# Relative-position bias strips of two attentions laid out by the host instead of built on the chip, in a four-block transformer forward pass in fp32

## The chip, the cores and the metric

The kernel runs on one core of one Trainium2 chip. The metric is device time in microseconds (us) of one execution; lower is better. Each kernel is executed several times and its median is given.

## The reference, cut to what matters

A sequence of 256 tokens and 16 meta tokens (272 rows in all), width 1024, goes through four blocks: neighbourhood attention and differential attention, each between two SwiGLU layers; then a pooling and recurrence block with its own feed-forward layers; then a block with window attention and a product-key expert layer. Two of the attentions add a bias that depends only on the distance between key and query, looked up in a table of 32 buckets by 8 heads:

```python
# differential attention, T = 272 keys
bias = rel_table[t5_bucket(key_pos[None, :] - q_pos[:, None])]
logits = einsum('bhsqd,bhskd->bhsqk', q_blk, k) + bias.transpose(2, 0, 1)[None, :, None]
...
# window attention, query block of 128, keys of this block and the one before
dist = qi + BLOCK - kj
bias = rel_bias[t5_bucket_3(jnp.maximum(dist, 0))]
valid = (dist >= 0) & (dist < WINDOW) & (blk * BLOCK - BLOCK + kj >= 0)
scores = jnp.where(valid, scores + bias, -jnp.inf)
```

The bias rows of one head are shifted copies of one vector over distance: 543 distances in the first case, 383 in the second.

## The kernel before, in words

Every matrix product is made to fp32 accuracy from split operands. Weights come from DRAM in units of up to 128 x 1024 fp32 values (512 KB) into a ring of four slots, `raw`. For each unit ScalarE (ACT) writes the leading part `wh` (`act_split`, L372), VectorE (DVE) writes the rest `wl` (`dve_split`, L378), and TensorE (PE) makes three matmuls for each piece (L420 to L422): `wh` by `xh`, `wh` by `xl`, `wl` by `xh`. One unit is 4 x 2 x 3 = 24 matmuls of 272 columns.

The order of everything is written out by hand, engine by engine, with semaphores:

- **SyncE (SP)** only streams the weight units, for all layers in order (`stream_layer`, L362). It issues the load of unit n once unit n-4 has been split by DVE. These loads are queue q1 in the trace.
- **ACT** splits a unit once it has landed and once PE has finished with the unit four before it; its other work is written between the splits. ACT's own queue (q10) carries the constants and biases: twelve small loads at the start (L1266, semaphore `in_const`), the four loads of the neighbourhood attention's bias windows `na_bias` (L1292, 1088 KB each), and what the change is about.
- **DVE** waits for `in_const` before its first instruction on loaded data (L1650), then splits the first four units and goes on with the first norm.
- **GpSimd (POOL)** streams and reduces the `ada` weights beside the middle of the program and gathers expert rows by indirect DMA (queue q0) in its last 700 us.

The biases of the two later attentions are made in five steps. The host sends two one-hot matrices (32 x 543 and 32 x 383), both tables (32 x 8 each) and a mask (8 x 383) with the constants. PE multiplies tables by one-hots (L1462 to L1464); DVE copies the 8 rows out of PSUM and adds the mask (L1658 to L1660) into `relb`, on 8 partitions. After the second norm ACT's queue stores `relb` to a DRAM scratch `rel_scratch`, 128 times over (L1295, `rel_stored`):

```python
act.dma_start(rel_d.rearrange("q h r -> h q r"), relb.unsqueeze(1).to_broadcast([8, P, REL1 + REL3])
              ).then_inc(rel_stored, 16)
```

It is issued right behind the four `na_bias` loads and ahead of `walk(act, L["qkv0"], ...)`, the product that makes queries, keys and values of the neighbourhood attention: 12 blocks of 2 units, 24 units in all. Two skewed reads then take, for partition q, a row that starts q places further left: `dab` (128 x 8 x 416, L1281, issued when the neighbourhood attention is over; needed by the differential attention, which waits for `toep_in`) and `wbias` (128 x 8 x 256, issued after the fourth feed-forward layer; needed by the window attention, `late_in`). `relb`, the one-hots and the mask lie in the space of `dab`, which the neighbourhood attention's second group of heads also writes, so DVE waits there for `rel_stored` (in `dve_na`).

In the product `qkv0` PE turns the value tiles after blocks 2 and 4 (L1480, L1481). The neighbourhood attention `pe_na` begins with its scores (L621); DVE adds the bias windows (L790). The product behind it is `o0` (8 units), then the layer `gu01`.

Of the kernel before, what the change touches and what calls it, by code (L numbers as in the profile page):

```python
# [20 lines left out]
F32 = mybir.dt.float32  # L21
F32R = mybir.dt.float32r
U32 = mybir.dt.uint32
ALU = mybir.AluOpType
# [19 lines left out]
REL1 = 2 * T1 - 1  # L44
REL3 = 3 * P - 1
# [78 lines left out]
def program(nc, dram, out):  # L124
# [43 lines left out]
    tabs = sb("tabs", [BUCKETS, 2, 8])  # L168
# [23 lines left out]
    oneh = late[0:BUCKETS, 0:REL1 + REL3]  # L192
    relb = late[0:8, D:D + REL1 + REL3]
    maskw = late[0:8, 2 * D:2 * D + REL3]
# [33 lines left out]
    rel_ready = sem("rel_ready")  # L228
    rel_copied = sem("rel_copied")
    rel_stored = sem("rel_stored")  # L230
# [543 lines left out]
    def dve_na(v):  # L774

        def logits(p):
            g = p // 4
            i = g // 2
            if p % 4 == 0:
                v.wait_ge(in_bias[g], 16)  # L780
                if g == 1:
                    v.wait_ge(rel_stored, 16)
                if g >= 2:
                    v.wait_ge(pair_copied, turn("rest", g - 2))
# [462 lines left out]
    rel_d = dram["rel_scratch"]  # L1247
    N_CONST = 12
# [3 lines left out]
    def _(act):  # L1252
# [4 lines left out]
            (oneh[:, 0:REL1], dram["oneh1"]), (oneh[:, REL1:], dram["oneh3"]),  # L1257
            (tabs[:, 0, :], dram["t5_rel_bias"]), (tabs[:, 1, :], dram["rel_bias_3"]), (maskw[:], dram["maskw"]),
# [18 lines left out]
        R = REL1 + REL3  # L1277

        def skewed(dst, offset, width):

            return act.dma_start(dst, bass.AP(tensor=rel_d.tensor, offset=offset,  # L1281
                                              ap=[[8 * R - 1, P], [R, 8], [1, width]]))
# [8 lines left out]
        for g in range(NA_GROUPS):  # L1291
            act.dma_start(bias[:, g // 2, 8 * (g % 2):8 * (g % 2) + 8, :],  # L1292
                          dram["na_bias"][:, g // 2, 8 * (g % 2):8 * (g % 2) + 8, :]).then_inc(in_bias[g], 16)
        act.wait_ge(rel_copied, 2)
        act.dma_start(rel_d.rearrange("q h r -> h q r"), relb.unsqueeze(1).to_broadcast([8, P, REL1 + REL3])  # L1295
                      ).then_inc(rel_stored, 16)

# [14 lines left out]
        act.wait_ge(rel_stored, 16)  # L1312
        skewed(dab[:], T1 - 1 - P - META, STRIP).then_inc(toep_in, 16)
# [75 lines left out]
        skewed(wbias, REL1 + P - 1, 2 * P).then_inc(late_in, 16)  # L1389
# [67 lines left out]
    def _(pe):  # L1457
# [4 lines left out]
        pe.matmul(bank[6][0:8, 0:512], tabs[:, 0, :], oneh[:, 0:512], start=True, stop=True)  # L1462
        pe.matmul(bank[7][0:8, 0:REL1 - 512], tabs[:, 0, :], oneh[:, 512:REL1], start=True, stop=True)
        pe.matmul(bank[7][0:8, 128:128 + REL3], tabs[:, 1, :], oneh[:, REL1:], start=True,  # L1464
                  stop=True).then_inc(rel_ready, 1)
# [177 lines left out]
    def _(v):  # L1643
# [13 lines left out]
        v.wait_ge(rel_ready, 1)  # L1657
# [727 lines left out]
```

## Time and profile before

| | before |
|---|---|
| median of 3 runs | 2639.7 us |
| lowest, highest | 2635.54, 2641.02 us |
| profiled execution, its own time | 2634.51 us |
| span of the profiled execution | 2632.8 us |
| granted TensorE clock, mean | 0.911 |
| PE busy | 2264.4 us (86%) |
| weight loads (PEld) busy | 1833.1 us (70%) |
| DVE busy | 1596.0 us (61%) |
| ACT busy | 967.8 us (37%) |
| POOL busy | 754.9 us (29%) |
| moved by DMA | 555.39 MB, mean 211 GB/s |

The span runs from the first to the last record of the profiled execution; what lies around it is 1.7 us. An engine's busy share says how much of the span it works, not whether it sets the end: for that one reads which wait ends last in each stage. A matmul's duration in the trace overlaps its neighbours; the distance between starts is what one costs.

### The profile page before, as it was taken

The numbers are of one execution on the slowest core, as the hardware profiler recorded it, in microseconds if no ns is written. First come the engines' busy times: TensorE is split into PE (matmuls) and PEld (weight loads), VectorE is DVE, ScalarE is ACT, GpSimd is POOL, SyncE is SP. The second block draws the span as 40 slices with busy tenths as digits, with TensorE's granted clock in tenths as the row PEclk, the third lists the DMA queues.
The fourth block names the chain that finished last, engine by engine and source line by source line (L and its number), as shares of the span: only waits on it lengthen the run. The fifth ranks groups of instructions, "written<-read, shape, count | busy, mean of one in ns | idle before, by whom it ended". The sixth has DMA issues, their size and how long they took to land.

```text
span 2632.8 us, 37731 instructions
## 1 busy us (share of the span) xinstructions
PE 2264.4 (86%) x13552; PEld 1833.1 (70%) x13552; DVE 1596.0 (61%) x2965; ACT 967.8 (37%) x1763; POOL 754.9 (29%) x732
## 2 busy tenths in 40 slices
PE   7998888999899898789997899895787787777878
PEld 7998767999899794579986899882673232232323
DVE  4545347654864665677457664566676666676652
ACT  4444253444444334334445453533432112121210
POOL 0000008100810460063000000000037777777774
PEclk9999998999899895689998999995799999999999
DMA  5555635555565460146543356540169999999997
GB/s 178 173 167 180 160 94 177 193 172 172 165 203 171 144 228 1 40 146 204 170 136 113 121 184 190 175 138 17 64 219 407 409 409 408 405 406 398 408 401 293
DMA packets 157152, 555.39 MB, mean 211 GB/s; under 512 B 17440, under 2 KB 22088, under 8 KB 156264
## 3 DMA queue, kind: packets, MB, share of 16 engines
q0 software_dynamic: 80640, 293.64, 28.9%
q1 hardware_dynamic: 70480, 244.87, 28.6%
q10 hardware_dynamic: 5912, 15.33, 2.4%
q8 instruction: 69, 1.13, 0.2%
q14 instruction: 51, 0.42, 0.1%
HBM read 548.93 MB, written 4.84 MB: 210 GB/s over the span
## 4 chain that ended last, share of the span: by engine, by line
PE 61%; DVE 14%; DMA 12%; POOL 6%; issue 4%; ACT 2%; ACTq 0%; DVEq 0%; POOLq 0%
PE psum L420 16%; PE psum L422 16%; PE psum L421 16%; PE psum L1615 6%; DMA space<-in_peer_u,idxs 5%; DMA raw<-in_na_qkv 3%; POOL raw L2221 2%; PE psum L478 2%; POOL space L2212 2%; DMA dab<-in_peer_u,idxs 2%; DVE sq L1210 1%; DVE wl L378 1%; DVE xl L1102 1%; DVE psum L1091 1%; DMA raw<-in_peer_v,idxs 1%
## 5 line engine op out<-in xcount | busy, mean ns | idle before, releaser
L378 DVE TENSOR_TENSOR wl<-raw,wh 128x1024 fp32r<-128x1024 f32 (+1 forms) x475 | 609.6, 1288 | 604.6 <-ACT wh L372 602.8
L420 PE MATMUL psum<-xh,wh 128*128 128x272 f32 (+1 forms) x2760 | 818.2, 296 | 104.4 <-DVE xl L1102 86.4
L422 PE MATMUL psum<-xh,wl 128*128 128x272 f32 (+1 forms) x2760 | 808.8, 293 | 0.0
L421 PE MATMUL psum<-xl,wh 128*128 128x272 f32 (+1 forms) x2760 | 807.5, 293 | 0.0
L372 ACT ACTIVATE wh<-raw 128x1024 fp32r<-128x1024 f32 (+1 forms) x475 | 491.0, 1037 | 528.1 <-PE psum L422 458.4
L420 PEld LDWEIGHTS psum<-xh,wh 128*128 128x128 f32 x2760 | 538.2, 195 | 118.1 <-issue 87.3
L421 PEld LDWEIGHTS psum<-xl,wh 128*128 128x128 f32 x2760 | 539.4, 195 | 0.0
L422 PEld LDWEIGHTS psum<-xh,wl 128*128 128x128 f32 x2760 | 538.9, 195 | 0.0
L1615 PE MATMUL psum<-raw,space 128*128 128x512 f32 x688 | 344.5, 639 | 102.9 <-ACT space L1452 52.8
L2212 POOL DMA_INDIRECT space<-in_peer_u,idxs x160 | 153.6, 960 | 775.3 <-DVE idxs L2014 726.2
L1615 PEld LDWEIGHTS psum<-raw,space 128*128 128x128 f32 x688 | 130.0, 201 | 315.0 <-issue 188.4
L1920 DVE SCALAR_TENSOR_TENSOR sq<-space,psum 128x1024 f32<-128x1024 f32 x160 | 195.1, 1220 | 134.2 <-DMA space<-in_peer_u,idxs 131.2
L420 PE MATMUL psum<-hidh,wh 128*128 128x272 f32 (+1 forms) x960 | 276.1, 288 | 0.0
L422 PE MATMUL psum<-hidh,wl 128*128 128x272 f32 (+1 forms) x960 | 276.0, 287 | 0.0
L421 PE MATMUL psum<-hidl,wh 128*128 128x272 f32 (+1 forms) x960 | 275.2, 287 | 0.0
L2184 POOL TENSOR_TENSOR space<-space,cond 128x1024 f32<-128x1024 f32 x48 | 95.7, 1993 | 503.7 <-PE psum L502 498.8
L1615 PE MATMUL psum<-vt,space 128*128 128x512 f32 x336 | 170.9, 643 | 47.4 <-DMA vt<-in_peer_v,idxs 24.8
L2221 POOL DMA_INDIRECT raw<-in_peer_v,idxs x172 | 161.6, 940 | 70.6 <-issue 40.9
L421 PEld LDWEIGHTS psum<-hidl,wh 128*128 128x128 f32 x960 | 181.8, 189 | 0.0
L422 PEld LDWEIGHTS psum<-hidh,wl 128*128 128x128 f32 x960 | 181.6, 189 | 0.0
L420 PEld LDWEIGHTS psum<-hidh,wh 128*128 128x128 f32 x960 | 181.6, 189 | 0.0
L1920 DVE SCALAR_TENSOR_TENSOR sq<-dab,psum 128x1024 f32<-128x1024 f32 x96 | 117.0, 1220 | 85.8 <-DMA dab<-in_peer_u,idxs 85.8
(277 smaller groups left out, 2261.8 us busy)
## 6 DMA issues: line engine op xcount, KB each, us to landing
raw<-in_gu SPq DMA_DIRECT2D x176, 512.0 KB, 4.0
raw<-in_dn SPq DMA_DIRECT2D x96, 512.0 KB, 4.2
space<-in_ada POOLq DMA_DIRECT2D x48, 512.0 KB, 4.8
raw<-in_up SPq DMA_DIRECT2D x32, 512.0 KB, 3.7
raw<-in_in SPq DMA_DIRECT2D x30, 512.0 KB, 3.7
raw<-in_dn SPq DMA_DIRECT2D x32, 384.0 KB, 3.2
raw<-in_na_qkv SPq DMA_DIRECT2D x24, 512.0 KB, 15.0
raw<-in_da_qkv SPq DMA_DIRECT2D x24, 512.0 KB, 4.7
```

Of the source, the lines that this page charges most:

```text
L372: act.activation(wh[:, n % SLOTS, 0:width], raw[:, n % SLOTS, 0:width], ACT.Copy).then_inc(hi_done, 1)
L378: v.tensor_tensor(wl[:, n % SLOTS, 0:width], raw[:, n % SLOTS, 0:width], wh[:, n % SLOTS, 0:width].bitcast(F32), ALU.subtract).then_inc(sp ...
L420: pe.matmul(dst, wh[:, s, w_], xh_, start=first, stop=False)
L421: pe.matmul(dst, wh[:, s, w_], xl_, start=False, stop=False)
L422: mm = pe.matmul(dst, wl[:, s, w_], xh_, start=False, stop=last)
L478: mm = pe.matmul(bank[4][:, 0:width], ones[:], sq[:, c, 0:width], start=(c == 0), stop=(c == n - 1))
L1091: did(v.reciprocal(bank[5][:, 0:width], bank[5][:, 0:width]))
L1615: mm = pe.matmul(bank[4 * (n // PH) + b][:, :], diag[:, k, :], vrow[g % V_RING][:, b * 512:(b + 1) * 512], start=False, stop=False, skip_g ...
L1920: v.scalar_tensor_tensor(out=junk[g % 2], in0=urow[g % U_RING], scalar=1.0, in1=psum[:, 6:8, :].rearrange("p a b -> p (a b)"), op0=ALU.mul ...
L2184: ins = pool.tensor_tensor(dst, x0, x1, op)
L2212: pool.indirect_dma_start(out=urow[g % U_RING], out_offset=None, in_=dram["peer_u"], in_offset=bass.IndirectOffsetOnAxis(ap=idxs[:, g:g + ...
L2221: pool.indirect_dma_start(out=vrow[g % V_RING], out_offset=None, in_=dram["peer_v"], in_offset=bass.IndirectOffsetOnAxis(ap=idxs[:, g:g + ...
```

## The change

The host computes both strips itself, with the same bucket functions, and sends them as two inputs, `da_bias` (128 x 8 x 416 fp32, 1664 KB) and `wa_bias` (128 x 8 x 256, 1024 KB). Each is loaded by one DMA on ACT's queue at the place in ACT's program where the skewed read was. Gone are five of the twelve constant loads, three (in two PSUM banks) matmul groups, three DVE instructions, the store, the scratch, the semaphores `rel_ready`, `rel_copied`, `rel_stored` and all waits on them.

```diff
-    oneh = late[0:BUCKETS, 0:REL1 + REL3]
-    relb = late[0:8, D:D + REL1 + REL3]
-    maskw = late[0:8, 2 * D:2 * D + REL3]
...
                 v.wait_ge(in_bias[g], 16)
-                if g == 1:
-                    v.wait_ge(rel_stored, 16)
...
-    N_CONST = 12
+    N_CONST = 7
...
             (cols[:], dram["cols"]), (ident[:], dram["ident"]), (halves[:], dram["halves"]),
-            (oneh[:, 0:REL1], dram["oneh1"]), (oneh[:, REL1:], dram["oneh3"]),
-            (tabs[:, 0, :], dram["t5_rel_bias"]), (tabs[:, 1, :], dram["rel_bias_3"]), (maskw[:], dram["maskw"]),
...
-        act.wait_ge(rel_copied, 2)
-        act.dma_start(rel_d.rearrange("q h r -> h q r"), relb.unsqueeze(1).to_broadcast([8, P, REL1 + REL3])
-                      ).then_inc(rel_stored, 16)
...
         act_na(act)
-        act.wait_ge(rel_stored, 16)
-        skewed(dab[:], T1 - 1 - P - META, STRIP).then_inc(toep_in, 16)
+        act.dma_start(dab[:], dram["da_bias"]).then_inc(toep_in, 16)
...
-        skewed(wbias, REL1 + P - 1, 2 * P).then_inc(late_in, 16)
+        act.dma_start(wbias, dram["wa_bias"]).then_inc(late_in, 16)
...
-        pe.matmul(bank[6][0:8, 0:512], tabs[:, 0, :], oneh[:, 0:512], start=True, stop=True)
-        pe.matmul(bank[7][0:8, 0:REL1 - 512], tabs[:, 0, :], oneh[:, 512:REL1], start=True, stop=True)
-        pe.matmul(bank[7][0:8, 128:128 + REL3], tabs[:, 1, :], oneh[:, REL1:], start=True,
-                  stop=True).then_inc(rel_ready, 1)
...
-        v.wait_ge(rel_ready, 1)
-        v.tensor_copy(relb[:, 0:512], bank[6][0:8, 0:512])
-        v.tensor_copy(relb[:, 512:REL1], bank[7][0:8, 0:REL1 - 512]).then_inc(rel_copied, 1)
-        v.tensor_tensor(relb[:, REL1:], bank[7][0:8, 128:128 + REL3], maskw[:], ALU.add).then_inc(rel_copied, 1)
...
+def da_strip(table):
+
+    rel = np.arange(STRIP)[None, :] - P - META - np.arange(P)[:, None]
+    buckets = np.vectorize(t5_bucket_both)(rel)
+    return table[buckets].transpose(0, 2, 1)
...
-    dram["rel_scratch"] = nc.dram_tensor("rel_scratch", (P, 8, REL1 + REL3), F32).ap()
```

How the instructions move on ACT's queue, at the two places where work goes. First the start of the program, before:

```order
L1254 DMA h<-in_xT 128x2176
L1266 DMA cols<-in_cols 128x359
L1266 DMA ident<-in_ident 128x128
L1266 DMA halves<-in_halves 128x128
L1266 DMA dab<-in_oneh 32x543
L1266 DMA dab<-in_oneh 32x383
L1266 DMA tabs<-in_t_rel_bias 32x8
L1266 DMA tabs<-in_rel_bias 32x8
L1266 DMA dab<-in_maskw 8x383
L1266 DMA lamv<-in_da_lambda 128x256
L1266 DMA sinks<-in_sinks 128x8
L1266 DMA iota<-in_iota 128x16
```

and with the change (the line numbers of that kernel are its own):

```order
L1242 DMA h<-in_xT 128x2176
L1252 DMA cols<-in_cols 128x359
L1252 DMA ident<-in_ident 128x128
L1252 DMA halves<-in_halves 128x128
L1252 DMA lamv<-in_da_lambda 128x256
L1252 DMA sinks<-in_sinks 128x8
L1252 DMA iota<-in_iota 128x16
L1252 DMA cond<-in_cols 128x8
```

The load of `cond`, the last constant in both, moves from thirteenth to eighth in the queue. Second, the same queue between the second norm (L1034) and the product `qkv0`, before:

```order
L1034 ACTIVATE xh<-br 128x272 x8
L1292 DMA space<-in_na_bias 128x2176 x4
L1295 DMA rel_scratch<-dab 8x128x926
L372 ACTIVATE wh<-raw 128x1024 x4
L1302 COPY sil<-space 128x512
```

and with the change:

```order
L1023 ACTIVATE xh<-br 128x272 x8
L1272 DMA space<-in_na_bias 128x2176 x4
L363 ACTIVATE wh<-raw 128x1024 x4
L1278 COPY sil<-space 128x512
L363 ACTIVATE wh<-raw 128x1024 x4
```

The store is gone and nothing takes its place; the order of the splits and copies behind it is the same.

## Rows read from the trace of the kernel before

**Rows 1.** The page, the chain that ended last: share of the span by line.
```profile
PE psum L420 16%; PE psum L422 16%; PE psum L421 16%; PE psum L1615 6%; DMA space<-in_peer_u,idxs 5%; DMA raw<-in_na_qkv 3%; POOL raw L2221 2%; PE psum L478 2%; POOL space L2212 2%; DMA dab<-in_peer_u,idxs 2%; DVE sq L1210 1%; DVE wl L378 1%; DVE xl L1102 1%; DVE psum L1091 1%; DMA raw<-in_peer_v,idxs 1%
```

**Rows 2.** DMA issues: count, KB each, median us from issue to landing.
```profile
raw<-in_na_qkv SPq DMA_DIRECT2D x24, 512.0 KB, 15.0
raw<-in_da_qkv SPq DMA_DIRECT2D x24, 512.0 KB, 4.7
space<-in_na_bias ACTq DMA_DIRECT2D x4, 1088.0 KB, 9.1
...
rel_scratch<-dab ACTq DMA_DIRECT2D x1, 3704.0 KB
...
dab<-rel_scratch ACTq DMA_DIRECT2D x1, 1664.0 KB, 9.9
```

**Rows 3.** The chain in order of time, product qkv0: start us, us, what.
```profile
261.15 13.53 DMA raw<-in_na_qkv
274.70 1.07 ACT wh L372
275.80 1.24 DVE wl L378
277.05 20.13 DMA raw<-in_na_qkv
...
321.61 18.22 DMA raw<-in_na_qkv
```

**Rows 4.** Waits of ACT's splits, stretch 264 to 346: us, times, longest.
```profile
ACT wh L372 <- DMA raw<-in_na_qkv: 59.5, 15, 4.7
```

**Rows 5.** The same for stretch 916 to 976, the product qkv1.
```profile
ACT wh L372 <- PE psum L422: 39.2, 20, 2.0
```

**Rows 6.** DMA queues, stretch 266 to 340: packets, MB, share of 16 engines.
```profile
q10 hardware_dynamic: 966, 3.55, 37.9%
```

**Rows 7.** Timeline of PE, product qkv0 and the start of the attention.
```profile
264.60 0.38 PE L1480 MATMUL psum<-ident,space 128*128 128x128 f32 x2
...
265.83 0.38 PE L420 MATMUL psum<-xh,wh 128*128 128x272 f32 x1
...
272.35 0.29 PE L420 MATMUL psum<-xh,wh 128*128 128x272 f32 x1
272.73 0.29 PE L420 MATMUL psum<-xh,wh 128*128 128x272 f32 x1
...
345.22 0.29 PE L422 MATMUL psum<-xh,wl 128*128 128x272 f32 x1
347.62 1.19 PE L621 MATMUL psum<-space 64*128 64x272 f32 x8 [2.11 <-DVE space L1690]
```

**Rows 8.** Timeline of ACT, product qkv0: splits, idle before, releaser.
```profile
262.00 1.06 ACT L372 ACTIVATE wh<-raw 128x1024 fp32r<-128x1024 f32 x1 [1.62 <-DMA raw<-in_na_qkv]
...
269.20 1.06 ACT L372 ACTIVATE wh<-raw 128x1024 fp32r<-128x1024 f32 x1 [2.75 <-DMA raw<-in_na_qkv]
```

**Rows 9.** Timeline of DVE: the first logits of the neighbourhood attention.
```profile
348.61 0.43 DVE L790 CUSTOM_DVE_ANT_0 sq<-psum,space 128x272 f32<-128x272 f32 x1
```

**Rows 10.** The chain in order of time, start of the program.
```profile
7.13 8.12 DMA cond<-in_cols
...
15.65 4.55 DVE wl L378 x4
...
28.19 0.23 PE psum L422
```

**Rows 11.** Timeline of ACT, start of the program.
```profile
12.10 3.88 ACT L372 ACTIVATE wh<-raw 128x1024 fp32r<-128x1024 f32 x4
```

**Rows 12.** DMA queues, stretch 12 to 15: packets, MB, share of 16 engines.
```profile
q10 hardware_dynamic: 757, 0.24, 49.0%
```

**Rows 13.** Waits of ACT's splits, stretch 396 to 432, product o0.
```profile
ACT wh L372 <- PE psum L422: 5.5, 3, 3.4
```

**Rows 14.** DMA queues, stretch 1940 to 2630, the expert layer.
```profile
q0 software_dynamic: 73673, 268.24, 98.7%
```

More of the change, by code:

```diff
@@ L43 @@
 BUCKETS = 32
-REL1 = 2 * T1 - 1
-REL3 = 3 * P - 1
 EPS = 1e-6
@@ L167, in program @@
     iota16 = sb("iota16", [P, TOPK])
-    tabs = sb("tabs", [BUCKETS, 2, 8])
     small = sb("small", [P, 96])
@@ L227, in program @@
     consts_set = sem("consts_set")
-    rel_ready = sem("rel_ready")
-    rel_copied = sem("rel_copied")
-    rel_stored = sem("rel_stored")
     late_in = sem("late_in")
@@ L1245, in _ @@
         sp.wait_ge(stored, 32)
-    rel_d = dram["rel_scratch"]
-    N_CONST = 12
+    N_CONST = 7
     @block.scalar
@@ L1276, in _ @@
         act_leading(act, lambda c: br[:, c, :], lambda c: act.wait_ge(xf_ready, c + 1), T1)
[L1277 to L1282, printed above, removed]
         act_ffn(act, 0, 0)
@@ L2267, in shape_constants @@
     f = np.float32
-    oneh1 = np.zeros((BUCKETS, REL1), f)
-    for n in range(REL1):
-        oneh1[t5_bucket_both(n - (T1 - 1)), n] = 1
-    oneh3 = np.zeros((BUCKETS, REL3), f)
-    maskw = np.full((8, REL3), NEG, f)
-    for n in range(REL3):
-        dist = 2 * P - 1 - n
-        if 0 <= dist < P:
-            maskw[:, n] = 0
-            oneh3[t5_bucket_causal(dist), n] = 1
     halves = np.zeros((P, P), f)
@@ L2282, in shape_constants @@
     invc = np.stack([f(1) / np.minimum(t, w).astype(f) for w in (2, 4, 8, 16)])
-    return {"ident": np.eye(P, dtype=f), "halves": halves, "oneh1": oneh1, "oneh3": oneh3,
-            "maskw": maskw, "invc": invc, "iota16": np.arange(TOPK, dtype=f)}
+    return {"ident": np.eye(P, dtype=f), "halves": halves, "invc": invc, "iota16": np.arange(TOPK, dtype=f)}
 def blocks_of(w, cols=BLOCK):
@@ L2315, in na_windows, with wa_strip @@
     return out.transpose(1, 0, 2, 3)
+def da_strip(table):
+    rel = np.arange(STRIP)[None, :] - P - META - np.arange(P)[:, None]
+    buckets = np.vectorize(t5_bucket_both)(rel)
+    return table[buckets].transpose(0, 2, 1)
+def wa_strip(table):
+    dist = P + np.arange(P)[:, None] - np.arange(2 * P)[None, :]
+    inside = (dist >= 0) & (dist < P)
+    buckets = np.vectorize(t5_bucket_causal)(np.where(inside, dist, 0))
+    return np.where(inside[:, None, :], table[buckets].transpose(0, 2, 1), np.float32(NEG))
 def lay_out(a):
@@ L2365, in lay_out @@
     d["sinks_3"] = a["sinks_3"]
-    d["t5_rel_bias"], d["rel_bias_3"] = a["t5_rel_bias"], a["rel_bias_3"]
+    d["da_bias"], d["wa_bias"] = da_strip(a["t5_rel_bias"]), wa_strip(a["rel_bias_3"])
     d["peer_u"], d["peer_v"] = a["peer_u_3"][0], a["peer_v_3"][0]
```

## The prediction

> **What bounds the kernel now.** I read the chain of work that ended last first. It is mostly matmuls, and among the waits for data one line stands out that is neither the expert layer's gathers nor arithmetic: loads of the weights of `qkv0`, 3% of the span [rows 1]. The DMA issues tell why that line is odd: the 24 units of `qkv0` took a median of 15.0 us from issue to landing, the 24 equal units of `qkv1` 4.7 us [rows 2]. Something slows memory traffic during `qkv0` alone. In the chain by time this is a run of DMA waits of 13.53, then 20.13 to 18.22 us, with one split by ACT and one by DVE between each pair [rows 3]. The view of waits says the same by stretch: between 264 and 346 us ACT's splits waited 59.5 us for weights, in 15 of its units [rows 4]; in the same product of the next block, between 916 and 976 us, they waited for PE only [rows 5]. So `qkv1` is bound by PE, `qkv0` by DMA.
>
> What else moves then is ACT's queue: the 4 x 1088 KB of `na_bias` and behind them the store to the scratch, 3704 KB [rows 2]. Between 266 and 340 us queue q10 moved 3.55 MB, which is nearly all of the store's 3.79 MB, and its packets took 37.9% of 16 engines' time [rows 6], that is 6 of 16 engines' whole time for 48 GB/s. The store reads 8 partitions only, and it lasts as long as the slow landings do. That is the resource the change gives back.
>
> **Term 1, the product `qkv0`.** I replay it without the store. Up to 264.60 us PE was not yet late: that is when the first turning of values begins, after 6 of 24 units, and it ends at 265.83 [rows 7], so it takes 1.23 us. From there 18 units and a second turning remain. At full clock three matmuls take 0.38 us (272.35 to 272.73; more exactly 0.378 between neighbouring starts [rows 7]), so a unit of 24 takes 3.02 us. PE would end at 265.83 + 18 x 3.02 + 1.23 = 321.4 us. It ended at about 345.35 (last start 345.22 plus one spacing [rows 7]). Behind it the last unit in the ring must be split before the attention's first logits: 1.07 us on ACT, 1.24 us on DVE [rows 3] and 0.2 us of handing over, so the logits could start at 323.9 us; they started at 348.61 [rows 9]. **Gain 24.7 us.**
>
> Will weights keep up in those 18 units? A unit's load is issued after the split of the unit four before, so it may take 4 x 3.02 - 1.07 - 1.24 = 9.8 us without stopping PE. While `na_bias` is moving this is not met: the splits at 262.00 and 269.20 us waited for weights [rows 8]. But the second is only 0.35 us later than PE would have allowed (one unit of PE, 3.02 us, after 265.83 us), and PE has up to four split units before it. Once both `na_bias` and the store are gone, nothing but weights is left on the queues, and the landing to compare is 4.7 us [rows 2], where the `ada` stream runs beside it. Bounds: if the queue behind `na_bias` cost PE one whole unit, the gain is 21.7; if the hand-over at the end shrinks to nothing, 24.9.
>
> Here the Trainium skill has a rule on the store itself (SBUF — State Buffer, Door 1: The DMA port swizzle): a transfer is as fast as the number of the 16 ports that its partitions reach, and partitions 0 to 7 reach two of them. By it the store alone would last about 70 us (an estimate from that page's 436 GB/s over 16 ports), whatever else moves, and no place in the program would make it quick. The trace agrees in size: 3.55 MB took the 74 us between 266 and 340 us [rows 6].
>
> **Term 2, the start.** DVE's first work on data waits for the last of the constants: the chain has 8.12 us for `cond`, then four splits, 4.55 us [rows 10]. That load is issued five places earlier now. How much earlier it lands is not shown. The most is the issue's own advance and what ACT allows: its first split ends at 12.10 + 3.88/4 = 13.1 us [rows 11], the four splits of DVE now begin at 15.65, so at most 2.5 us. The least is nothing, if the engines are busy with other bytes. I take the nearest row: between 12 and 15 us queue q10 had 49.0% of the engines for 0.24 MB [rows 12]; the five loads are 0.13 MB of such small rows, so 0.13/0.24 x 0.49 x 3 = **0.8 us**. The three matmul groups lie in DVE's splitting time, and the three copies of DVE lie behind PE's first products (the chain is on PE at 28.19 us [rows 10]): both cost nothing now, so they give nothing.
>
> **Term 3, the two strip loads.** They keep their places and sizes, but their rows become long (13 KB and 8 KB a partition instead of 1.7 and 1 KB). The read of `dab` took 9.9 us [rows 2] and is needed only by the differential attention of the next block; during it and after it no split waited for a load, only for PE [rows 13]. I take 0. If that cover is gone, the price is one late unit of `gu01`, at most the load's own 9.9 us less the 9.8 us of slack: nothing again, up to 3 us if it meets the `ada` loads badly.
>
> A rule that speaks against the change (DMA: Bandwidth & Descriptors, Queues, rings and completion order, of the Trainium skill): a DMA engine takes turns between queues by whole packets. Longer rows on ACT's queue could then take a larger part of each turn from the weights beside them. By it `o0` or `gu01` could lose a few us, the 3 us above; no row here shows rows of that length beside those weights.
>
> **Sum.** 24.7 + 0.8 + 0 = 25.5 us. The profiled execution took 2634.5 us, so the same execution would take 2609.0 us. It is 5.2 us under the median of the runs shown (2639.7), so against the median I say **2614.2 us**. All that follows `qkv0` (the `ada` stream too, which starts at the end of the attention's logits) waits for semaphores and not for a time, so it shifts as a whole.
>
> **Rivals.**
>
> *The stage stays bound by DMA in part.* `na_bias` comes first in the queue, and the waits began while it was moving [rows 8]; if the backlog it leaves is what delays PE, half of term 1 is lost: 2627 us. Against it: the lateness was only 0.35 us at 269.20 us, and the landings of 20 us come long after `na_bias` is over. Chance 0.06.
>
> *The gain is given back.* Something later would have to wait for what used to be ready early, or the change's loads must land where PE waits. I find no wait between `qkv0` and the end that hangs on a time rather than on work. It would give about 2638 us. Chance 0.03.
>
> *Slower.* Place: the expert layer at the end. Its gathers keep the DMA engines full for 690 us: 98.7% of their time for 268.24 MB [rows 14]. The inputs in DRAM change (a scratch goes, two inputs come), so the two expert tables can lie at other addresses. Price: 6.9 us for each per cent of rate. It decides from 25.5/6.9 = 3.7% on; at 5% the time is 2639.7 - 25.5 + 34.5 = 2649 us. Against it: 268.24 MB in 690 us is 389 GB/s with random rows all over the tables, and random rows have no layout to lose. Chance 0.02.
>
> *The change doesn't do what it says.* The store is off the queue for certain by the order of instructions; I leave it no chance of its own.
>
> **How the numbers follow.** The forecast has 0.89, the rivals 0.06, 0.03 and 0.02. This kernel's measurement can tell about 0.2%, 5.3 us, from no change. Faster by more than that: forecast and first rival, 0.95. Within: the gain given back, 0.03. Slower: 0.02. Range: the best is 24.9 + 2.5 = 27.4 us of gain, the worst of the forecast 21.7 + 0 - 3 = 18.7 us, that is 2612.3 to 2621.0 against the median; the profiled execution, 5.2 us under that median, shows how far one execution can lie under it, so the low end goes down to 2606; the high end I set at 2622. That leaves out the rivals and little else.
>
> **What would show it.** In the changed profile: the median landing of `in_na_qkv` falls from 15.0 to about 5 or 6 us; the splits of ACT in `qkv0` wait for PE and not for DMA after about 20 us of it; the line of `in_na_qkv` leaves the chain; the first logits (L790 before) start at about 323 us; DVE's first split at about 14.8 us instead of 15.6; from there to the end all distances are the old ones. It is wrong if landings in `qkv0` stay over 10 us after `na_bias` is in (then the store was not the cause), if PE stops in the first third of `qkv0`, or if the expert layer's GB/s fall.

## The result, and the profile after

| | before | with the change |
|---|---|---|
| median | 2645.19 us (11 runs) | 2623.8 us (11 runs) |
| lowest, highest | 2635.54, 2656.33 us | 2615.93, 2625.23 us |
| profiled execution | 2634.51 us | 2624.61 us |
| its span | 2632.8 us | 2622.9 us |
| PE busy | 2264.4 us | 2263.6 us |
| moved by DMA | 555.39 MB | 551.47 MB |

The change makes the kernel faster: the ratio is 0.9922, 95% interval 0.9903 to 0.9941, and the medians differ by 21.4 us. Forecast were 25.5 us and a time of 2614.2 us, range 2606 to 2622. The measured time lies outside that range, 1.8 us above its upper end and 9.6 us above the forecast. Of these 9.6 us, 5.5 are the starting point (before has a median of 2645.19 us over 11 runs, where the forecast had 2639.7 us of three) and 4.1 are gain that did not come. The two profiled executions differ by 9.9 us only, so there the miss is 15.6 us.

The line numbers of the changed kernel: splits L363 (ACT) and L369 (DVE), the three matmuls L411 to L413, first logits of the neighbourhood attention L779. In the kernels of the experiments they are up to seven higher.

**The product `qkv0`** went as forecast. The DMA issues on the page of the changed kernel answer [rows 2]:

```profile
raw<-in_na_qkv SPq DMA_DIRECT2D x24, 512.0 KB, 3.9
raw<-in_da_qkv SPq DMA_DIRECT2D x24, 512.0 KB, 4.4
```

The 24 units of `qkv0` land in 3.9 us instead of 15.0, as quick as those of `qkv1`. The waits of the changed kernel from 264 to 321 us (us, times, longest) answer [rows 4]:

```profile
ACT wh L363 <- PE psum L413: 35.6, 18, 3.3
```

ACT's splits wait for PE only; no wait on a weight is left. The queues from 266 to 316 us answer [rows 6] (packets, MB, share of 16 engines):

```profile
q1 hardware_dynamic: 2228, 8.09, 49.7%
q8 instruction: 3, 0.05, 0.4%
q14 instruction: 2, 0.02, 0.1%
```

ACT's queue q10, 37.9% before, moves nothing. PE's timeline at the end of the product, which answers [rows 7]:

```profile
320.87 0.29 PE L413 MATMUL psum<-xh,wl 128*128 128x272 f32 x1
321.81 1.19 PE L612 MATMUL psum<-space 64*128 64x272 f32 x8 [0.66 <-DVE space L1657]
```

and DVE's, at the start of the program and at the first logits, which answers [rows 9] and [rows 10]:

```profile
13.72 0.23 DVE L1621 CUSTOM_DVE_ANT_0 lamv<-lamv 128x64 f32<-128x64 f32 x1 [12.57 <-DMA cond<-in_cols]
...
14.02 4.63 DVE L369 TENSOR_TENSOR wl<-raw,wh 128x1024 fp32r<-128x1024 f32 x4
...
323.49 0.43 DVE L779 CUSTOM_DVE_ANT_0 sq<-psum,space 128x272 f32<-128x272 f32 x1
```

The first logits start at 323.49 us instead of 348.61, so 25.1 us are gained up to here, against 25.5 forecast. From here on they are given back. The same four instructions of ACT, by its timeline: the last evacuation of the neighbourhood attention, the second piece of the norm before layer `gu11`, the norm's squares after that layer's down product, and a copy shortly before the expert layer. Before:

```profile
396.44 0.60 ACT L772 ACTIVATE xh<-psum 128x512 fp32r<-128x512 f32 x1 [1.53 <-PE psum L664]
...
1156.38 0.43 ACT L1034 ACTIVATE xh<-br 128x272 fp32r<-128x272 f32 x1 [2.27 <-DVE br L1115]
...
1360.18 0.78 ACT L1022 ACTIVATE sq<-br 128x272 f32<-128x272 f32 x2 [1.64 <-DVE br L1176]
...
1930.51 0.37 ACT L1422 COPY space<-psum 128x256 f32<-128x256 f32 x1 [1.05 <-PE psum L422]
```

and with the change:

```profile
380.06 0.60 ACT L763 ACTIVATE xh<-psum 128x512 fp32r<-128x512 f32 x1 [1.53 <-PE psum L655]
...
1140.34 0.43 ACT L1023 ACTIVATE xh<-br 128x272 fp32r<-128x272 f32 x1 [2.27 <-DVE br L1104]
...
1347.82 0.78 ACT L1011 ACTIVATE sq<-br 128x272 f32<-128x272 f32 x2 [1.64 <-DVE br L1165]
...
1920.97 0.37 ACT L1397 COPY space<-psum 128x256 f32<-128x256 f32 x1 [1.05 <-PE psum L413]
```

The lead is 25.1 us at the first logits, 16.4 at the end of the neighbourhood attention, 16.0 before `gu11`, 12.4 behind it, 9.5 before the expert layer, 9.9 at the end. So 8.7 us go in the neighbourhood attention, 3.7 in `gu11`, 2.8 between it and the expert layer. The first has its reason in the granted clock. Windows of the changed kernel there (us, busy time of PE, PEld, DVE, ACT, POOL with counts, PEclk, DMA share, GB/s):

```profile
320.00:324.00 4.00, 2.84 (x50) 2.09 (x48) 3.23 (x7) 2.34 (x2) 0.00 (x0) 1.00 0.55 175
324.00:328.00 4.00, 1.71 (x10) 1.17 (x11) 3.03 (x14) 2.80 (x10) 0.00 (x0) 0.94 0.37 133
328.00:332.00 4.00, 4.00 (x19) 2.97 (x18) 0.81 (x4) 2.60 (x10) 0.00 (x0) 0.50 0.00 0
...
340.00:344.00 4.00, 4.00 (x17) 2.97 (x16) 0.93 (x5) 1.73 (x6) 0.00 (x0) 0.50 0.00 0
...
348.00:352.00 4.00, 4.00 (x33) 3.16 (x32) 1.98 (x10) 2.77 (x9) 0.00 (x0) 1.00 0.00 0
```

After a window in which PE had been busy for 1.71 of 4.00 us, the clock is 0.50 (1.2 GHz of 2.4) for some 20 us, and PE, busy all the time by its records, does 17 to 19 matmuls in each stretch of 4 us from 328 to 344 us, instead of 33. The same place in the profile of before:

```profile
344.00:348.00 4.00, 1.89 (x16) 1.63 (x17) 4.00 (x6) 2.46 (x3) 0.00 (x0) 1.00 0.82 239
...
352.00:356.00 4.00, 4.00 (x24) 2.56 (x24) 1.62 (x8) 3.11 (x11) 0.00 (x0) 0.75 0.08 29
356.00:360.00 4.00, 4.00 (x32) 3.00 (x31) 1.65 (x9) 3.58 (x14) 0.00 (x0) 1.00 0.00 0
```

Here the clock falls too, but it is back before 356 us: it is low for 3.4 us in all (0.82 between 348 and 352 us, 0.75 in the next 4 us). Whether that belongs to the change or to the execution the experiments must say.

### The profile page after: what moved, and what is told of

Same layout as the page of the kernel before. It is cut to its first block, busy times and chain, and to the rows that moved or that the text cites. A ratio compares the mean times of both kernels' runs of the same rounds, so it can differ in the third digit from the quotient of the medians.

```text
span 2622.9 us, 37710 instructions
## 1 busy us (share of the span) xinstructions
PE 2263.6 (86%) x13546; PEld 1832.2 (70%) x13546; DVE 1593.2 (61%) x2962; ACT 968.2 (37%) x1763; POOL 756.2 (29%) x732
## 2 busy tenths in 40 slices
DMA packets 154120, 551.47 MB, mean 210 GB/s; under 512 B 17296, under 2 KB 19856, under 8 KB 152976
## 4 chain that ended last, share of the span: by engine, by line
PE 63%; DVE 15%; DMA 10%; POOL 6%; issue 4%; ACT 2%; ACTq 0%; DVEq 0%; POOLq 0%
PE psum L411 17%; PE psum L413 17%; PE psum L412 17%; DMA space<-in_peer_u,idxs 6%; PE psum L1586 5%; POOL raw L2188 2%; POOL space L2179 2%; PE psum L469 2%; DMA raw<-in_peer_v,idxs 2%; DVE sq L1199 1%; DVE xl L1091 1%; DVE psum L1080 1%; DVE h L1129 1%; PE psum L549 1%; POOL vt L2188 1%
## 5 line engine op out<-in xcount | busy, mean ns | idle before, releaser
L369 DVE TENSOR_TENSOR wl<-raw,wh 128x1024 fp32r<-128x1024 f32 (+1 forms) x475 | 605.8, 1279 | 586.7 <-ACT wh L363 584.7
L411 PE MATMUL psum<-xh,wh 128*128 128x272 f32 (+1 forms) x2760 | 815.0, 295 | 94.2 <-DVE xl L1091 88.2
L413 PE MATMUL psum<-xh,wl 128*128 128x272 f32 (+1 forms) x2760 | 806.3, 292 | 0.0
L363 ACT ACTIVATE wh<-raw 128x1024 fp32r<-128x1024 f32 (+1 forms) x475 | 491.0, 1037 | 504.6 <-PE psum L413 502.6
L411 PEld LDWEIGHTS psum<-xh,wh 128*128 128x128 f32 x2760 | 535.5, 194 | 106.5 <-issue 88.7
L413 PEld LDWEIGHTS psum<-xh,wl 128*128 128x128 f32 x2760 | 535.9, 194 | 0.0
L411 PE MATMUL psum<-hidh,wh 128*128 128x272 f32 (+1 forms) x960 | 276.1, 288 | 0.0
L413 PE MATMUL psum<-hidh,wl 128*128 128x272 f32 (+1 forms) x960 | 276.0, 288 | 0.0
L413 PEld LDWEIGHTS psum<-hidh,wl 128*128 128x128 f32 x960 | 181.6, 189 | 0.0
L411 PEld LDWEIGHTS psum<-hidh,wh 128*128 128x128 f32 x960 | 181.6, 189 | 0.0
L1586 PEld LDWEIGHTS psum<-vt,space 128*128 128x128 f32 x336 | 63.1, 200 | 151.8 <-issue 85.4
```

The lines of the kernel that those rows point to most:

```text
L363: act.activation(wh[:, n % SLOTS, 0:width], raw[:, n % SLOTS, 0:width], ACT.Copy).then_inc(hi_done, 1)
L369: v.tensor_tensor(wl[:, n % SLOTS, 0:width], raw[:, n % SLOTS, 0:width], wh[:, n % SLOTS, 0:width].bitcast(F32), ALU.subtract).then_inc(sp ...
L411: pe.matmul(dst, wh[:, s, w_], xh_, start=first, stop=False)
L413: mm = pe.matmul(dst, wl[:, s, w_], xh_, start=False, stop=last)
L1586: mm = pe.matmul(bank[4 * (n // PH) + b][:, :], diag[:, k, :], vrow[g % V_RING][:, b * 512:(b + 1) * 512], start=False, stop=False, skip_g ...
```

## The experiments

Each was compared with before on the same chip; medians of before were 2644.04 to 2646.86 us in these comparisons (11 to 27 runs each), with single runs from 2631.59 to 2657.95 us.

**Both kernels again, unchanged (e1, e2).**

> The changed kernel unchanged, a second profiled execution. Theory A (the neighbourhood attention's length depends on how long TensorE's clock is at the low level in it, which differs from execution to execution): the stretch from its first logits to the start of the product o0 is 47 to 56 us long, about 48 where the low level lasts 3.4 us and 56 where it lasts 20, and the execution's time moves with it. Theory B (the change itself makes the attention slow, by 8 us): the stretch is 56 us again, with the low level at the same place. Ratio to the kernel before by both 0.990 to 0.994.

> The kernel before unchanged, a second profiled execution. Theory A: its attention too can be 48 or 56 us long, and the first profile (2634.5 us, the shortest of all its executions) was a lucky one; this one lies nearer 2645 us. Theory B: the attention is 48 us long again. In both the landings in qkv0 are 15 us in the median and the first logits start at about 348.6 us. Ratio 1.000.

e1: 2622.92 us, ratio 0.9908 (0.9872 to 0.9943). Its profile has the low clock as long as the first one of the change, 20.5 us (in stretches of 4 us from 324 us on, 0.68, four times 0.50, then 0.76), and an attention of 55.9 us. e2: 2642.72 us, ratio 0.9996 (0.9973 to 1.0019). Windows of e2, the kernel before:

```profile
352.00:356.00 4.00, 4.00 (x18) 2.38 (x14) 1.62 (x8) 2.56 (x9) 0.00 (x0) 0.50 0.17 65
...
376.00:380.00 4.00, 4.00 (x19) 3.01 (x17) 0.81 (x4) 1.75 (x6) 0.00 (x0) 0.50 0.00 0
```

The kernel before has the low clock as well, here until about 380 us; its span is 2642.7 us, 9.9 us above the profile that I predicted from. So two executions of one kernel had it for 3.4 and for 30.7 us: in the kernel before, its length belongs to the execution, and the profile that I predicted from was one of the short ones. That the change does not favour the long ones is not shown by these profiles; the next experiments bear on it.

**The store put back, from 8 partitions and from 128 (e3, e4).** In both the changed kernel stores 3704 KB of zeros at the old place, with the old waits of ACT and DVE on it; the content is not used.

```diff
+        act.dma_start(dram["rel_scratch"].rearrange("q h r -> h q r"),
+                      late[0:8, D:D + 926].unsqueeze(1).to_broadcast([8, P, 926])).then_inc(rel_stored, 16)
```

and in e4 `dram["rel_scratch"]` from `late[:, D:D + 926].unsqueeze(1).to_broadcast([P, 8, 926])`.

> The changed kernel with only a store put back: 3704 KB, from 8 partitions, on ACT's queue behind na_bias, as before (of zeros, into a scratch that nothing reads; with DVE's and ACT's old waits on it). Theory of the prediction (the store is the whole of term 1): landings in qkv0 15 us in the median, first logits about 23 us later than with the change, at 346.6 us, ratio to before about 0.999. Rival (na_bias or something else is the cause): first logits stay at 323.5 us.

> The same store of 3704 KB, but from 128 partitions instead of 8. If the few partitions make the store slow (two ports of 16, as the Trainium skill has it in SBUF — State Buffer, Door 1), it is over in about 10 us at the 390 GB/s seen while na_bias moved, landings in qkv0 stay near 4 us but for the first ones, and the first logits start 0 to 8 us later than with the change (323.5 us). Rival (writing 3704 KB to DRAM in 3.7 KB rows is slow whatever the source): 70 us of slow landings again, first logits at about 346 us.

e3: 2655.7 us, ratio 1.0033 (1.0008 to 1.0057). e4: 2624.27 us, ratio 0.9918 (0.9891 to 0.9945). A DMA issue of e3 from 246 to 345 us, and its queue q10 from 266 us on, when only the store is left in it:

```profile
raw<-in_na_qkv SPq DMA_DIRECT2D x16, 512.0 KB, 19.6
...
q10 hardware_dynamic: 930, 3.42, 34.3%
```

and its waits from 264 to 346 us:

```profile
ACT wh L365 <- DMA raw<-in_na_qkv: 59.9, 15, 5.4
```

The issues of e4 from 246 to 345 us, and its q10 from 266 to 294 us, again the store alone:

```profile
raw<-in_na_qkv SPq DMA_DIRECT2D x16, 512.0 KB, 6.8
...
rel_scratch<-dab ACTq DMA_DIRECT2D x1, 3704.0 KB, 32.5
...
q10 hardware_dynamic: 794, 2.88, 25.4%
```

and its waits:

```profile
ACT wh L365 <- PE psum L415: 34.5, 18, 3.3
ACT wh L365 <- DMA raw<-in_na_qkv: 1.5, 1, 1.5
```

From 8 partitions ACT's splits wait 59.9 us for weights, as before (59.5, [rows 4]); the first logits are at 350.48 us. From 128 partitions the same bytes are in DRAM 32.5 us after their issue (I had expected 10), and the first logits start at 322.61 us, no later than without a store. So the store costs its time by being read from 8 partitions, not by its bytes and not because it writes to DRAM. The Trainium skill (SBUF — State Buffer, Door 1: The DMA port swizzle) says that a transfer's rate goes by how many of the 16 ports its partitions reach. The trace agrees: 8 partitions moved 3.42 MB of q10 between 266 and 345 us, 43 GB/s, and by the two rows of q10 one packet took 0.47 us from 8 partitions and 0.14 us from 128 (share times 16 engines times the stretch, divided by the packets). By the packets' records, though, e3 also never had more than 8 packets of the store under way at once, and e4 up to 16. The two runs change both together, so how much is the slower packet and how much the smaller number stays open. A version that computes the rows on 128 partitions and stores them from there was not tried.

Put back, the store costs more than its removal gained: e3's median is 31.9 us above the change, and its first logits are 27.0 us later, where 23 were expected. The rest is behind them: in its profile the low clock of the neighbourhood attention lasts 41 us, from 352 us on, and the stop described below is there. Why its first logits are 1.9 us later than those of before, I can't say; in e6, too, whose filler comes only behind them, they are at 350.63 us.

**A filler for PE in its gap (e5, e6).** In the changed kernel PE waits 2.09 us for ACT behind the first scores; in the kernel before it waits 2.11 us for DVE ahead of them [rows 7] and 1.41 us for ACT behind them. 14 matmuls of 272 columns into a free bank, nobody reads them, fill the gap behind the scores; e5 has them on the change, e6 on before.

```diff
         pe.wait_ge(values_spread, 2)
+        for _ in range(14):
+            pe.matmul(bank[5][:, 0:T1], xh[:, 0, 0:P], xh[:, 1, :], start=True, stop=True)
```

> The changed kernel with 14 idle matmuls of 272 columns (results never read) on TensorE in the gap between the scores and the first turning of the neighbourhood attention, about 1.8 us of work where TensorE stood idle for 2.1 us. Theory A (low clock in the attention, set off by that gap, is what took back 8 us): the granted clock stays at 1.00 from 316 to 360 us, the stretch from first logits to o0 is about 46 to 48 us, the profiled span is 2612 to 2616 us, ratio to the kernel before 0.988 to 0.990. Theory B (the attention is slow for another reason, as waits for copies of ACT): same clock trouble or not, the stretch stays near 56 us and the ratio at 0.992.

> The same 14 idle matmuls in the kernel before. Theory A: its attention too is 46 to 48 us long every time, its longest executions (2650 and over) go, ratio 0.996 to 0.998; and against e5, where the clock is alike in both, the change is worth 22 to 26 us, as my sum had it. Theory B: ratio 1.000 or a little over, and e5 and e6 are 20 us apart as the two kernels are.

e5: 2615.36 us, ratio 0.9897 (0.9867 to 0.9927). e6: 2637.16 us (2631.89 to 2642.01), ratio 0.9975 (0.9953 to 0.9997). Windows of e5:

```profile
324.00:328.00 4.00, 3.19 (x23) 2.28 (x22) 2.93 (x14) 2.90 (x10) 0.00 (x0) 1.00 0.40 131
328.00:332.00 4.00, 4.00 (x32) 3.07 (x31) 1.62 (x8) 3.29 (x12) 0.00 (x0) 1.00 0.00 0
```

PE is busy 3.19 us of that window instead of 1.71, and the clock stays at 1.00. In the eight profiles with the filler (e5, e6, e8, e10 to e14) it is low for at most 3 us of this attention, and the executions of before around 2655 us are gone in e6's ten runs. That the long stretch of low clock comes from the gap is thus shown; so is the price, 8.4 us of the changed kernel's median (2623.8 - 2615.36; 7.3 if each is set against before of its own comparison) and 6.9 us of before's (2644.04 in that comparison - 2637.16). Since both pay about alike, this takes next to nothing from the change's gain by medians; it is the two single profiles that differ in it by 8.7 us. The gap makes the long stretch possible and not certain: e4, without a filler, had the low clock for 3.4 us only, and its profile took 2615.81 us.

**Where the rest goes: the stop in `gu11` (e7, e9 to e14).** The waits of PE from 1156 to 1360 us in the changed kernel show a line that before does not have:

```profile
PE psum L411 <- DVE wl L369: 1.9, 1, 1.9
```

The windows of the changed kernel there:

```profile
1192.00:1196.00 4.00, 2.12 (x12) 1.90 (x11) 4.00 (x2) 0.00 (x0) 3.64 (x3) 0.82 0.19 56
1196.00:1200.00 4.00, 4.00 (x27) 4.00 (x26) 2.68 (x4) 1.53 (x3) 2.40 (x2) 0.76 0.72 225
```

The stop is 1.9 us. Behind it the clock is at 1.2 GHz for 3.4 us, in which PE does what it would do in half the time, so 1.7 us more are lost: together 3.6 of the 3.7 us. In e14 below the same stop leaves the clock at 1.00, and there `gu11` loses only 2.1 us.

The profiles of e1, e3, e4, e5 and e8 were alike in the stop, e2 and e6 without it. These two and before load twelve constants, the others seven. Tried in turn:

*e7* loads the five small inputs again (as zeros where they are no longer computed with; nothing uses them), on the change.

```diff
+            (oneh[:, 0:543], dram["oneh1"]), (oneh[:, 543:], dram["oneh3"]),
+            (tabs[:, 0, :], dram["t5_rel_bias"]), (tabs[:, 1, :], dram["rel_bias_3"]), (maskw[:], dram["maskw"]),
```

> The changed kernel with the five small constant loads put back on ACT's queue (nothing reads them). Prices term 2 alone: DVE's first split goes from 14.0 back to 15.6 us, and the program behind it is 1.6 to 2.0 us later; if term 2 were 0.8 us as predicted, it starts at 14.8. Ratio to before 0.992 to 0.994.

2621.75 us, ratio 0.992 (0.9891 to 0.9949). DVE's timeline of e7:

```profile
15.53 2.36 DVE L372 TENSOR_TENSOR wl<-raw,wh 128x1024 fp32r<-128x1024 f32 x2
...
325.00 0.43 DVE L782 CUSTOM_DVE_ANT_0 sq<-psum,space 128x272 f32<-128x272 f32 x1
```

With the start of before, its first logits are 23.6 us ahead of before and 1.5 us behind the change. And PE's stop in `gu11` is gone. *e10* is e7 with the filler:

> e5 and e7 together: 14 idle matmuls at the head of the neighbourhood attention, and the twelve constant loads. If the two effects add, the attention is 46 to 48 us long, gu11 has no stop, and against e5 it loses 1.6 us at the start and gains 3.6 us in gu11: 2 us under e5, ratio to the kernel before 0.988 to 0.990. If the stop in gu11 comes from the phase between GpSimd's reductions and VectorE's splits, it may appear or not: then the time is within 2 us of e5 on either side.

2611.47 us (2609.58 to 2612.47), ratio 0.9875 (0.9846 to 0.9904), 3.9 us under e5 although DVE's first split is 1.4 us later (15.44 us against 14.09) and the first logits 0.5 us later (323.88 against 323.39). The two profiles of twelve constants thus put the first logits 1.1 us apart, and what the later start costs there can't be read from one of them. *e9* only allocates the tile `tabs` again (addresses), *e11* is e5 with a `memset` of 1.31 us on DVE that puts its first split at 15.61 us (the later start), *e12* is e5 with the five inputs in DRAM, not loaded (their placement):

> The changed kernel with only the tile of the two tables (64 bytes a partition) allocated again, unused. All five profiles so far with seven constants and without that tile lose 3.6 us between the norm ahead of the layer gu11 and its end (one stop of TensorE of 1.9 us and 3.4 us at the low clock behind it); the profiles with the tile (before, and the changed kernel with twelve constants) do not. If the addresses of the tiles behind it decide, the stop is gone here, and the kernel is 3.6 us faster than the change, ratio to before 0.989 to 0.991; if the phase set at the start of the program decides (the constants come 1.6 us earlier), the stop stays.

> e5 (seven constants, filler in the neighbourhood attention) with a memset of about 1.6 us on VectorE ahead of its first split: the start is as late as with twelve constants, but no load and no input comes back. e9 has ruled out the address of the tiles for the stop in gu11. If the phase set at the start decides, the stop is gone as in e10: TensorE waits for no split in gu11, and the kernel takes 2610 to 2613 us, 3 to 4 us under e5 although it starts later. If something else of the twelve constants decides (where the inputs lie in DRAM), the stop stays and the kernel takes 2616 to 2618 us.

> The filler kernel on the change (seven constants loaded), with the five old inputs (both one-hots, both tables, the mask; about 130 KB) present in DRAM again, in their old places of the list of inputs, but not loaded. Where the inputs lie in DRAM is so that of the kernel with the filler and twelve constants; the instructions are those of the filler kernel. It tells apart why the up product of layer gu11 has one stop of PE of 1.9 us at about 1190 us in every profile with seven constants and in none with twelve. If the placement of the later inputs decides: the stop is gone, the drift after 1156 us is under 0.5 us, and the profile takes about 2611 us, the median 2611 to 2613. If it is something of the loads themselves at the start: the stop of 1.9 us and the low clock behind it stay, profile about 2612 to 2616, median 2615 to 2618. First logits at about 323.5 us, low clock in the neighbourhood attention under 3 us, by both.

e9 2618.49 us (four runs, 2614.6 to 2626.95), e11 2617.24 (the median of five runs, 2615.55 to 2618.84; a sixth took 4199.94 us, for which I have no reason), e12 2616.46 (2615.13 to 2617.98): the stop of 1.9 us is in all three profiles. Three guesses of mine fell with them. What was left came from reading the place itself. Timelines of POOL and of DVE with the change:

```profile
1185.89 1.91 POOL L2151 TENSOR_TENSOR space<-space,cond 128x1024 f32<-128x1024 f32 x1
...
1185.54 3.35 DVE L369 TENSOR_TENSOR wl<-raw,wh 128x1024 fp32r<-128x1024 f32 x1 [1.67 <-ACT wh L363]
1188.82 2.44 DVE L1161 TENSOR_TENSOR hidl<-sil,hidh 128x272 f32 x2
```

and in e7:

```profile
1186.64 2.50 POOL L2156 TENSOR_TENSOR space<-space,cond 128x1024 f32<-128x1024 f32 x1
...
1186.17 1.22 DVE L372 TENSOR_TENSOR wl<-raw,wh 128x1024 fp32r<-128x1024 f32 x1 [1.55 <-ACT wh L366]
```

One of two nearly simultaneous operations is stretched: POOL's from 1.91 to 2.50 us in e7, DVE's from 1.22 to 3.35 us in the change, where PE then waits for it. The split came 0.12 us later there against what goes before (1.67 us of idle time instead of 1.55). The Trainium skill (SBUF — State Buffer, SBUF: two separate sides) calls the port pair that DVE and GpSimd share an exclusive lock, for which the loser "fully blocks". The trace agrees in size, 1.22 + 1.91 = 3.13 of the 3.35 us. It also says that whoever starts first gets the pair; by the records DVE started first in both kernels, by 0.35 us where it lost and by 0.47 us where it won (0.36 and 0.48 us in e14 and e13 below). By the recorded starts, then, the rule fails where DVE lost.

The 0.12 us lie between two instructions of ACT ahead of the split, in a loop over the units. The five loads make ACT's program five instructions longer, which was the next thing to try. *e13* has five copies of one column into an unused tile before `qkv0` instead, where ACT waits for PE, *e14* the same five behind `gu11`; both are built on e5.

```diff
+        for k in range(5):
+            act.copy(spare[:, k:k + 1], cols[:, 0:1])
         walk(act, L["qkv0"], act_split, None, values_out, unroll=True)
```

> The filler kernel on the change, with five tiny copies (one column each, into an unused tile) in ACT's program right before the product qkv0, where ACT waits for PE. They move every later instruction of ACT five places on, just as the five constant loads of before do, and change nothing at the start. In the seven-constant profile the first difference ahead of the stop in gu11 is a pause of 0.12 us between two of ACT's instructions in the loop over the units of the gate product; DVE's split so meets POOL's multiplication at another moment and takes 3.35 us instead of 1.22 us. Theory (where ACT's instructions lie decides): the pause and PE's stop of 1.9 us are gone, the first split there takes 1.2 us, the profile takes about 2611 us, the median 2611 to 2613. Rival (something the constant loads do at the start decides): the stop stays, the median 2615 to 2618.

> The same five copies and the same unused tile, but placed behind layer gu11 (right before the product in2). Every instruction of ACT up to the end of gu11 keeps its place. Theory (where ACT's instructions lie decides): PE's stop of 1.9 us in gu11 stays, as in the other profiles with seven constants, median 2615 to 2618. If the stop is gone here too, it is the tile or chance and not the place of the instructions.

e13: 2611.3 us (2608.75 to 2614.2), ratio 0.9858 (0.9834 to 0.9882). e14: 2616.94 us (2612.17 to 2620.18), ratio 0.9877 (0.9853 to 0.9902). ACT's and then DVE's timeline of e13:

```profile
1175.14 0.78 ACT L1073 ACTIVATE hidh<-sil 128x272 f32 x2 [5.34 <-DVE sil L1155]
...
1176.90 1.23 DVE L370 TENSOR_TENSOR wl<-raw,wh 128x1024 fp32r<-128x1024 f32 x1 [1.55 <-ACT wh L364]
```

and of e14:

```profile
1175.10 0.91 ACT L1073 ACTIVATE hidh<-sil 128x272 f32 x2 [5.33 <-DVE sil L1155]
...
1176.98 3.35 DVE L370 TENSOR_TENSOR wl<-raw,wh 128x1024 fp32r<-128x1024 f32 x1 [1.67 <-ACT wh L364]
```

The pair of `hidh` takes 0.78 us in the one and 0.91 in the other, and PE's stop of 1.9 us is there only in e14. Five instructions of ACT, some 900 us ahead, that compute nothing of use decide 5.6 us of the median. The other kernels with the filler agree: those with the stop have medians of 2615.36 (e5), 2617.24 (e11), 2616.46 (e12) and 2616.94 us (e14), those without 2611.47 (e10) and 2611.3 us (e13). A later start alone does not do it: e11's first split is as late as e7's (15.61 and 15.53 us), and its stop stays.

The loss behind `gu11` goes with the stop as well. Between the same two instructions of ACT as above (1360.18 and 1930.51 us before) the change loses 2.8 us, and the profiles of e1, e4, e9, e11 and e12 lose 2.8 to 3.1, those of e3 and e14 6.0 and 5.8; e5, with the stop, loses only 0.3, and e2, e6, e7, e10 and e13, all without it, lose nothing (all within 0.2 us). In the change it goes at two places, each with a longer low clock than before: 1.0 us up to 1477 us (granted 0.76 from 1464 to 1477.5, against 0.87 from 1476 to 1489 before) and 1.4 us between 1687 and 1704 us (0.93 from 1679 to 1705, against 1.00 from 1690 to 1715). What links it to the stop is not shown. From before `gu11` to the expert layer these profiles with the stop lose 3.9 us (e5) to 8.1 us (e3), the change 6.5.

**Filler in the two later attentions (e8).** Four extra matmuls of 256 columns ahead of each wait for probabilities in the differential and window attention, with e5's filler.

```diff
-            pe.wait_ge(p_ready, att0["pe"] + n + 1)
             if n >= 2:
                 pe.wait_ge(pt_copied, att0["pe"] + n - 1)
+            for _ in range(4):
+                pe.matmul(bank[4 + n % 2][:, 0:SEQ], xh[:, 0, 0:P], xh[:, 1, 0:SEQ], start=True, stop=True)
+            pe.wait_ge(p_ready, att0["pe"] + n + 1)
```

> e5 with, in addition, 4 idle matmuls of 256 columns ahead of each item's wait in the differential and the window attention, where the granted clock was 0.50 for 102 and 72 us. If the low clock costs time there, each item of the differential attention (4.0 us apart now) comes 0.5 to 1 us sooner and the kernel gains 12 to 24 us more; if the items are bound by the round trip through DVE and ACT, the idle matmuls only add their own time, 24 x 0.5 us.

2629.62 us (2628.34 to 2634.7), ratio 0.9943 (0.992 to 0.9966), 14.3 us over e5: the second of the two outcomes, for which I had 12 us. Windows of e8:

```profile
950.00:956.00 6.00, 6.00 (x50) 6.00 (x48) 3.46 (x4) 2.12 (x2) 0.00 (x0) 1.00 0.54 193
968.00:1000.00 32.00, 30.63 (x115) 20.42 (x114) 14.87 (x72) 11.24 (x43) 0.00 (x0) 0.50 0.00 1
1000.00:1040.00 40.00, 40.00 (x150) 27.50 (x151) 18.58 (x88) 14.80 (x57) 0.00 (x0) 0.50 0.00 1
1040.00:1077.00 37.00, 37.00 (x135) 26.52 (x132) 15.50 (x68) 13.70 (x47) 0.00 (x0) 0.50 0.14 43
```

By its records, whose ends are modelled, PE is busy without a gap from 1000 to 1077 us, and the clock stays at 0.50 all the while. The fillers only made the stage longer.

## Why the prediction was right, and where it was wrong

**What bounds `qkv0`: right.** The store was the cause, and that it is read from 8 partitions the reason; e3 and e4 show both. Whether it is by the ports or by the number of packets under way is open.

**Term 1, 24.7 us: 24.4 us measured.** From the first turning of values [rows 7] to the first logits before takes 84.01 us (264.60 to 348.61), the changed kernel 59.61 (263.88 to 323.49). The 84.0 us return in e2, the 59.6 in the profiles of e1, e7, e10 and e13, and no wait of PE but one of 0.7 us lies in them. The replay had 59.3.

**Term 2, 0.8 us: 1.6 us at DVE's first split, about 1 us at the first logits.** The load of `cond` is issued at 4.65 us instead of 7.13 and is there 9.05 us later; DVE's first split begins at 14.02 us instead of 15.57. Only 0.7 us of this is left when the turning begins. How much arrives differs between profiles of like kernels: the turning is at 263.88 us in the change and at 263.27 in e1, and with twelve constants at 265.39 in e7 and 264.27 in e10. At the first logits seven constants instead of twelve are worth 1.5 us by the change and e7, 0.5 us by e5 and e10. Mis-sized at the start of the program, within its bounds of 0 and 2.5; at the first logits one profile of each cannot tell it from 0.8. That the two terms add up to 25.1 us there, against 25.5, owes a little to that spread.

**Term 3, 0: right.** The two long-row loads of 1664 and 1024 KB landed in 7.7 us each. From 370 to 412 us ACT's splits waited 5.9 us for PE and for no load, as in [rows 13]. The Trainium skill's rule of turns by whole packets (DMA: Bandwidth & Descriptors, Queues, rings and completion order), which I weighed against the change, cost nothing here.

**"It shifts as a whole": the step of the gain that failed.** I wrote that all behind `qkv0` waits for semaphores and not for a time. Of semaphores that is true. But two things depend on when instructions meet: the granted clock, and which of DVE and POOL goes first. I put both at nothing, since I had found no wait that hangs on a time. The first costs both kernels about alike by medians. The second, with the low clock behind it, takes 4.1 us of the gain by medians (e5's 2615.36 against e13's 2611.3; e14 against e13 says 5.6). With both effects out of the way on both sides, e13 against e6, the change is worth 2637.16 - 2611.3 = 25.9 us by the two medians, or 28.7 if each is set against before of its own comparison (2646.86 - 2611.3 = 35.6 less 2644.04 - 2637.16 = 6.9). The forecast's sum was 25.5. The two ways of reckoning are 2.8 us apart, so that the first comes within 0.4 us of the sum is in part luck.

**The starting point: the other step that failed.** I set the profiled execution 5.2 us under the median of three runs and left it at that. Its reason is the low clock of the neighbourhood attention: 3.4 us only, against 30.7 in e2, whose span is 9.9 us longer (2642.7 - 2632.8). A kernel whose runs spread from 2632 to 2658 us cannot be placed by three of them: that is the 5.5 us, more than the 4.1 us of gain that did not come. Either miss alone would have left the time inside the range (2614.2 + 5.5 = 2619.7, 2614.2 + 4.1 = 2618.3 us); both together put it outside.

**The rivals.** Slower by the expert layer: no. Between 1930 and 2620 us the gathers' queue moved 268.35 MB at 98.8% of the engines' time, as in [rows 14]. Bound by `na_bias` in part: no, no wait on a weight. "The gain is given back" had 0.03, since I found no wait that hangs on a time; in one profile 15.2 of 25.1 us are given back, by medians 4. It should have had more.

**Open.** Why five instructions make ACT's loop pause 0.12 us: that they lie ahead of the loop decides, but what in it (their loading, for instance) no run here shows. Why most profiles with the stop in `gu11` have a longer low clock hundreds of microseconds later, and e5 not. And why the same low clock behind the same gap ends after 3.4 us in one execution and 31 us in another.

## What to carry to other kernels

A large store from few partitions can slow every load beside it for as long as it lasts (512 KB landed in 15.0 us instead of 3.9); look for landing times that differ between equal loads. The same bytes from 128 partitions cost nothing here, so spreading them is worth a try before moving the work off the chip. When a stage's start moves, the engines behind it keep their order but not their phase: before adding up a gain, look at the granted clock behind each gap of PE and at operations of DVE that run beside POOL's, and ask for more than one profile of before. A short gap of PE ahead of a stage that is bound by PE can cost several times its length, and some matmuls nobody reads are worth a try there; in a stage that is already at the low clock they cost their own time.

## What the runs showed of the hardware

- Behind gaps of 2.11 and 1.41 us in PE's work, with 1.7 us of scores between them, the clock was at 1.2 GHz for some 3 us in one execution of the kernel before and for some 30 us in another, though PE's records show it busy all the time behind it; with 14 matmuls in the second gap it was low for at most 3 us of the stage in each of eight profiles.
- In e8 PE was busy from 1000 to 1077 us without a gap, by records whose ends are modelled, and stayed at 1.2 GHz throughout.
- The same split on DVE took 1.22 or 3.35 us, and POOL's multiplication 1.91 or 2.50 us, depending on 0.12 us of phase between them.
- Five copies that nothing reads, in ACT's program some 900 us ahead, moved that phase and with it 5.6 us of the median (e13 against e14).
- 3704 KB written to DRAM from 128 partitions, beside weight loads at full demand, cost nothing measurable (2624.27 against 2623.8 us); from 8 partitions they cost 27 us at the first logits (350.48 against 323.49). A packet of the store took 0.47 us from 8 partitions with at most 8 under way, 0.14 us from 128 with up to 16.
